# Decode stage: four tiles for the cached memory's keys and values, two of them in the mixer's tile of transposed rows, and its steps laid evenly

**Profile.** The page is one execution under the profiler, slowest core; times in us unless marked ns, Lnnn a source line. Parts: engine busy times, 40 slices in busy tenths (PEclk is TensorE's granted clock), DMA queues, the critical chain, the costliest instruction groups (busy, mean ns, idle before and its releaser), DMA issues.

```text
span 2417.1 us, 40261 instructions; the slowest of 8 cores (2395.2 to 2417.1 us)
## 1 busy us (share of the span) xinstructions
PE 2340.3 (97%) x13638; PEld 1096.0 (45%) x13638; DVE 1238.9 (51%) x2483; ACT 1019.5 (42%) x2163; POOL 198.9 (8%) x475
## 2 busy tenths in 40 slices
PE   5999998999999999999999999999999999999998
PEld 2444443444444444444444444444444444444443
DVE  3443435654754665375533376546546753754343
ACT  4131235543662663365223275355525632743111
POOL 1011100010011001000101000100100010000000
PEclk9999998999999999999999999999999999999999
DMA  8989888786678668668997364853856566457541
GB/s 167 226 194 204 267 237 220 229 272 169 226 225 257 209 179 276 226 178 252 253 257 250 139 227 170 292 192 136 279 187 226 185 207 238 158 177 257 200 159 73
DMA packets 94744, 512.20 MB, mean 212 GB/s; under 512 B 14176, under 2 KB 14592, under 8 KB 53776
## 3 DMA queue, kind: packets, MB, share of 16 engines
q1 hardware_dynamic: 81584, 427.14, 51.9%
q0 software_dynamic: 7632, 47.32, 12.6%
q10 hardware_dynamic: 5328, 35.17, 4.2%
HBM read 483.61 MB, written 93.20 MB: 239 GB/s over the span
## 4 chain that ended last, share of the span: by engine, by line
PE 89%; DMA 4%; DVE 3%; ACT 2%; issue 2%; POOL 0%; DVEq 0%; ACTq 0%; SPq 0%; POOLq 0%
PE ps L710 46%; PE ps L766 19%; PE ps L871 6%; PE ps L754 5%; PE ps L846 5%; PE psT L692 2%; DMA ring<-scr_ff 2%; PE psT L905 2%; DMA xsb<-x_prompt 1%; PE ps L920 1%; PE ps L888 1%; ACT arena L1233 1%; PE ps L867 1%; DMA arena<-mem_kT 1%; PE ps L723 0%
## 5 line engine op out<-in xcount | busy, mean ns | idle before, releaser
L710 PE MATMUL ps<-xF,ring 128*128 128x512 bf16 x5280 | 1206.8, 381 | 3.2 <-DVE xF L1395 1.6
L710 PEld LDWEIGHTS ps<-xF,ring 128*128 128x128 bf16 x5280 | 503.6, 98 | 600.7 <-issue 35.8
L766 PE MATMUL ps<-ring,gT 128*128 128x512 bf16 x2068 | 472.1, 381 | 13.7 <-DMA ring<-scr_ff 12.2
L1159 ACT ACTIVATE tb<-ps 128x512 f32<-128x512 f32 x352 | 210.3, 598 | 560.6 <-PE ps L710 547.3
L1459 DVE SCALAR_TENSOR_TENSOR tb<-tb,ps 128x512 f32<-128x512 f32 x352 | 241.1, 685 | 399.7 <-ACT tb L1159 399.2
L1464 DVE TENSOR_TENSOR gT<-tb,ps 128x512 bf16<-128x512 f32 x330 | 227.1, 688 | 191.3 <-PE ps L710 167.1
L766 PEld LDWEIGHTS ps<-ring,gT 128*128 128x128 bf16 x2068 | 197.2, 98 | 246.2 <-issue 26.1
L1139 ACT ACTIVATE junk<-ps 128x1024 bf16<-128x1024 f32 (+1 forms) x96 | 98.3, 1024 | 313.8 <-PE ps L766 199.2
L1233 ACT ACTIVATE arena<-ps,ust 128x256 bf16<-128x256 f32 (+1 forms) x384 | 177.1, 471 | 78.7 <-DVE ust L1533 47.4
L1772 POOL TENSOR_SCALAR stat<-stat 128x1 f32<-128x1 f32 (+1 forms) x199 | 47.7, 240 | 1728.3 <-ACT junk L1139 932.0
L871 PE MATMUL ps<-xM,wmix 128*128 128x512 bf16 x704 | 166.3, 379 | 0.0
(11 more groups left out here) (209 smaller groups left out, 1674.5 us busy)
## 6 DMA issues: line engine op xcount, KB each, us to landing
ring<-scr_ff SPq DMA_DIRECT2D x238, 1024.0 KB, 8.0
xsb<-x_mid SPq DMA_DIRECT2D x96, 512.0 KB, 5.9
xsb<-x_prompt SPq DMA_DIRECT2D x64, 512.0 KB, 8.0
x_mid<-xsb SPq DMA_DIRECT2D x48, 512.0 KB, 8.3
ring<-w_ff POOLq DMA_DIRECT2D x17, 1024.0 KB, 14.2
scr_ff<-ring SPq DMA_DIRECT2D x17, 1024.0 KB, 16.5
scr_ff<-w_ff POOLq DMA_DIRECT2D x17, 1024.0 KB, 12.6
arena<-x_mid SPq DMA_DIRECT2D x32, 512.0 KB, 7.9
```

Of the source, the lines that this page charges most:

```text
L710: m = pe.matmul(ps[:, k, :], lhsT=w[:, kc, c0:c0 + 128], rhs=x[:, kc, :], start=kc == 0, stop=kc == 7)
L766: m = pe.matmul(ps[0:pn, pk + half, :], lhsT=lt, rhs=out_piece(n)[:, fc % 4, half * 512:(half + 1) * 512], start=fc == 0, stop=fc == NFC - 1)
L1159: i = act.activation(out=tb[:, k, :], in_=ps[:, banks_at.get(("g",) + key, 0), :], func=AF.Tanh, scale=0.5)
```

**Starting point.**

| | before |
|---|---|
| time, median of 3 runs | 2415.26 us (2413.67 to 2768.48) |
| profiled execution, its own time | 2418.6 us |
| span of the profiled slowest core | 2417.1 us (cores 2395.2 to 2417.1) |
| TensorE busy | 2340.3 us, 97% |
| VectorE, ScalarE, GpSimd busy | 51%, 42%, 8% |
| chain that ended last | PE 89%, DMA 4%, DVE 3%, ACT 2% |
| of it, DMA `arena<-mem_kT` | 1% |
| decode steps 11 to 22 on TensorE | 1222.4 to 1286.5 us |
| DMA share, 1240 to 1260 and 1260 to 1280 us | 1.02 and 0.97 |

**Computes.**

```python
def mem_attend(q, mk, mv):          # decode: q (128,1,4,64), mk and mv (128,256,4,64)
    s = jnp.einsum('bthd,bmhd->bhtm', q, mk).astype(jnp.float32) * (HEAD_DIM ** -0.5)
    p = jax.nn.softmax(s, axis=-1)
    o = jnp.einsum('bhtm,bmhd->bthd', p.astype(mv.dtype), mv)
    return o.reshape(q.shape[0], q.shape[1], Q_MEM)

    # in decoder_layer, for the decode rows
    xn = rms_norm(x, lp['ln_mix_pre'])
    q_swa, k_swa, v_swa, q_mem, x_rnn, g_rnn = jnp.split(xn @ lp['w_in'], IN_SPLITS, axis=-1)
    o_swa, nk, nv = swa_sample(q_swa, k_swa, v_swa, swa_cache[0], swa_cache[1], lp['swa_sinks'])
    o_mem = mem_attend(q_mem.reshape(B, T, MEM_HEADS, HEAD_DIM), mk, mv)
```

**Modification.** The groups get four buffers instead of two: two in `arena` as before, and the two halves of `xM` (columns 256 to 511 and 0 to 255). Group g of the keys and group g of the values use buffer g. Keys 0 are now loaded once tile 3's last projection has read `xM`, keys 1 where keys 0 were, keys 2 where keys 1 were, keys 3 in step 3, and values g in step 12 + g, as soon as keys g have been read. In `plan`, steps 12, 13, 19, 20 and 21 lose their larger weights (2.0 or 1.5) and weigh 1.0 like the others. The matmuls of the stage, their number and their shapes are unchanged.

```diff
@@ -134,21 +134,16 @@
 RG_LAST = 28 + 25
 
 
-S_WIDE = {12: 2.0, 13: 1.5, 19: 1.5, 20: 2.0, 21: 1.5}
 CACHE_COPY_AT = [(9, "g", 0, 12), (10, "g", 0, 12)]
 
 
 def weight(ev):
-    return S_WIDE.get(ev[1], 1.0) if ev[0] == "S" else {"op": 1.0, "P": 0.8, "U": 0.5}[ev[0]]
+    return {"op": 1.0, "P": 0.8, "U": 0.5, "S": 1.0}[ev[0]]
 
 
 PRE_LOAD = (4, 6, 8, 16)
 PRE_SQ = (10, 12, 14, 20)
 PRE_XN = (12, 14, 16)
-
-
-def mb(g):
-    return (g + 1) % 2
 
 
 def turns(ev):
@@ -388,7 +383,7 @@
 
     KTs = ab(0, 1040).rearrange("p (b k) -> p b k", b=DB)
     Vs = ab(1040, 1024).rearrange("p (b f) -> p b f", b=DB)
-    MB = [ab(2064 + i * 1024, 1024) for i in range(2)]
+    MB = [xM[:, :, 256:512]] + [ab(c0, 1024).rearrange("p (r k) -> p r k", r=8) for c0 in (3088, 2064)] + [xM[:, :, 0:256]]
     Ps = ab(4112, 260).rearrange("p (g k) -> p g k", g=4)
     PTs = ab(4372, 256).rearrange("p (g k) -> p g k", g=4)
     Pm = ab(4628, 512).rearrange("p (g k) -> p g k", g=4)
@@ -436,7 +431,7 @@
     wmix_cast = [sig("wmix_cast%d" % k) for k in range(2)]
     wmix_in = [sig("wmix_in%d" % k) for k in range(3)]
     s_in = [sig("s_in%d" % i) for i in range(5)]
-    mb_in = [sig("mb_in%d" % i) for i in range(2)]
+    mb_in = [sig("mb_in%d" % i) for i in range(4)]
     small_out = [sig("small_out%d" % i) for i in range(12)]
     ss_done = sig("ss_done")
     v_done = sig("v_done")
@@ -1014,8 +1009,8 @@
                 if g == 0:
                     for b in SB:
                         bk.take(pe, b, (s_act, "mexp"))
-                mb_in[mb(g)].wait_ge(pe, ("k", g))
-                mk = MB[mb(g)].rearrange("p (c i k) -> p c i k", c=2, i=4)
+                mb_in[g].wait_ge(pe, ("k", g))
+                mk = MB[g].rearrange("p (c i) k -> p c i k", c=2)
                 for i in range(4):
                     for cm in range(2):
                         m = pe.matmul(ps[32 * i:32 * i + 32, SB[g // 2], (g % 2) * 256:(g % 2 + 1) * 256], lhsT=QMB[:, cm, 4 * g + i, :],
@@ -1046,8 +1041,8 @@
                 if g == 0:
                     s_act.wait_ge(pe, "mpt")
                     bk.take(pe, OB, (s_dve, ("om", 1)))
-                mb_in[mb(g)].wait_ge(pe, ("v", g))
-                mvv = MB[mb(g)].rearrange("p (m i f) -> p m i f", m=2, i=4)
+                mb_in[g].wait_ge(pe, ("v", g))
+                mvv = MB[g].rearrange("p (m i) f -> p m i f", m=2)
                 for i in range(4):
                     for cm in range(2):
                         c0 = ((4 * g + i) * 2 + cm) * 2
@@ -1787,12 +1782,16 @@
         for k in range(NPIECE):
             cast_points[1 + k // 3, *(("u", 0, 9), ("o", 0, 1), ("o", 1, 1))[k % 3]] = k
 
+        def load_mem(kv, g):
+            src = (mem_kT if kv == "k" else mem_vp)[g].rearrange("p (r k) -> p r k", r=8)
+            mb_in[g].then_inc(pool.dma_start(out=MB[g], in_=src), (kv, g), 16)
+
         def sample_early(k):
             if k == 0:
                 pv_mm.wait_ge(pool, (3, 11))
                 u_step.wait_ge(pool, (3, 1, 3))
                 hist.wait_ge(pool, ("x", 4))
-                mb_in[mb(0)].then_inc(pool.dma_start(out=MB[mb(0)], in_=mem_kT[0]), ("k", 0), 16)
+                load_mem("k", 1)
             elif k == 8:
                 out_mm.wait_ge(pool, ("post", 1, 3, 3))
                 s_in[0].then_inc(pool.dma_start(out=KTs[:, :, 0:128], in_=swa_kT.rearrange("p (b k) -> p b k", b=DB)), "kT", 16)
@@ -1805,7 +1804,7 @@
                 rg_dve.wait_ge(pool, ("o", 3, 1))
                 pt_done.wait_ge(pool, (3, 11))
                 s_in[1].then_inc(pool.dma_start(out=Vs, in_=swa_vp.rearrange("p (b k) -> p b k", b=DB)), "v", 16)
-                mb_in[mb(1)].then_inc(pool.dma_start(out=MB[mb(1)], in_=mem_kT[1]), ("k", 1), 16)
+                load_mem("k", 2)
                 pool.memset(QB, 0.0)
                 pool.memset(QMB, 0.0)
                 pool.memset(ones16[0:1, :], 1.0)
@@ -1815,18 +1814,13 @@
                 i = pool.affine_select(out=Dm[0:DB, :], in_=Dn[0:DB, :], pattern=[[-1, DB], [0, 32]], compare_op=ALU.is_equal, fill=0.0,
                                        base=0, channel_multiplier=1)
                 s_pool.then_inc(i, "zero")
-            elif k in (12, 13):
+            elif k == 3:
+                s_mm.wait_ge(pool, ("p", 2))
+                load_mem("k", 3)
+            elif k in (12, 13, 14, 15):
                 g = k - 12
                 s_mm.wait_ge(pool, ("mk", g))
-                mb_in[mb(g)].then_inc(pool.dma_start(out=MB[mb(g)], in_=mem_kT[g + 2]), ("k", g + 2), 16)
-            elif k in (15, 16):
-                g = k - 15
-                s_mm.wait_ge(pool, ("mk", g + 2))
-                mb_in[mb(g)].then_inc(pool.dma_start(out=MB[mb(g)], in_=mem_vp[g]), ("v", g), 16)
-            elif k in (20, 21):
-                g = k - 20
-                s_mm.wait_ge(pool, ("mpv", g))
-                mb_in[mb(g)].then_inc(pool.dma_start(out=MB[mb(g)], in_=mem_vp[g + 2]), ("v", g + 2), 16)
+                load_mem("v", g)
 
         pool.memset(neg_half[:], -0.5)
         i = pool.memset(tb[:, 0, :], 1.0)
@@ -1902,6 +1896,9 @@
                     for i in range(2):
                         mi_scr[i].wait_ge(pool, "in")
                         wmix_cast[i].then_inc(pool.dma_start(out=wmix[:, i * 4096:(i + 1) * 4096], in_=w_mo[i]), ("out", MIX_ORDER[0]), 16)
+                elif ev == ("U", 3, 1):
+                    proj_mm.wait_ge(pool, (("g", 1), 3))
+                    load_mem("k", 0)
                 elif ev[0] == "U" and ev[2] == RG_LAST:
                     t = ev[1]
                     if t < NTILES - 1:
```

**Forecast.** TensorE, 97% busy, was taken to bound the kernel: 8.0 + 1.4 + 2.4 = 11.8 us removable, less 2 to 3 us given back, leaves about 9 us, so 2415 - 9 = 2406 us, range 2399 to 2417 us.

**Outcome.** About level: a run takes 0.42% more time than it did.

| | before | changed |
|---|---|---|
| time, median of 20 runs | 2413.14 us | 2423.47 us |
| ratio, with its 95% interval | | 1.0042 (1.0026 to 1.0059) |
| profiled execution, its own time | 2418.6 us | 2419.01 us |
| spans of the eight cores in it | 2395.2 to 2417.1 us | 2400.9 to 2417.5 us |
| DMA packets on the profiled core | 94744 | 98328 |

The forecast was 2406 us (2399 to 2417), a small gain; the change costs 0.4% (0.3 to 0.6%). The two profiled executions are nearly equal in their slowest core, so the loss has to be sought in the stage itself and over all eight cores, not in the two spans.

A forecast was written before the change was run, and what follows sets the result against it.

The forecast's parts named there:

- The bound and the size of the two stops: Decode stage: TensorE, 97% busy, waits 2.84 us for keys group 2 and 5.12 us for values group 3, 8.0 us removable.
- some 4 us of clock: FFN matmuls right after the decode stage's two waits run slower, 1.4 us after the first and 2.4 us after the second.
- Every values load has seven to eight steps to land: Decode stage with four buffers: values loads get seven to eight steps to land, so the 5.12 us values wait goes.
- The 2 to 3 us given back: Deducted from the 11.8 us for a shorter wait on last values or a ring piece, and for realigned small waits.
- The way to the other side: Decode stage: packed values loads delay a ring piece; a 12.0 us wait plus some 4 us clock loss, about 2420 us.
- 11.8 us: Decode stage: the most the change can remove, 8.0 us of TensorE waits plus 1.4 and 2.4 us of clock loss.

**Why the prediction was wrong.**

**The bound and the size of the two stops: right.** TensorE was taken as the limit, and its two stops in the decode stage, 2.84 us for keys and 5.12 us for values, with some 4 us of clock behind them, as what four buffers could remove. The stop for the keys went on every core. With all four values groups in 4 KB pieces of `arena` the stop for the values went too, on all eight cores, and 48 FFN matmuls behind it took 10.52 us, the full clock.

**"Every values load has seven to eight steps to land": wrong, and this is the step that failed.** The step took it that with seven to eight steps from issue to use each values load would be there in time. In the kernel before such a load landed in 11 us. In the changed kernel the last load had 31 us and took 42.5. I had read in the diff that two of the buffers are column halves of `xM` and did not ask what that makes of a transfer. **The main cause of the loss is this: a load into such a half is written in 512 byte pieces instead of 4 KB ones, and among the large packets of the weights' loads it gets too little of the full DMA engines.** In the first 29 us the values' queue moved 0.77 MB in 1100 packets at 20.1% of the engines' time; with the same issue times and 4 KB pieces it moved 2.10 MB in 576 packets at 43.7%. TensorE's wait for values 3 is 9.9 to 13.8 us on each core, more than both old stops together, and zero when only the destination of values 0 and 3 is changed. What that is worth shows in the medians of the faster and the slower core of each pair, each against the kernel before on the same chip:

| | faster core | slower core | ratio, slowest of eight |
|---|---|---|---|
| changed kernel | +4.7 us | +7.7 us | 1.0031 (1.0001 to 1.0061) |
| values all in 4 KB pieces | -4.9 us | -3.0 us | 1.0023 (0.9999 to 1.0046) |
| first keys load issued near 1140 us instead of 1005 us | +6.2 us | +5.6 us | 1.0023 (1.0009 to 1.0037) |
| both | -7.0 us | -5.3 us | 0.9974 (0.9963 to 0.9985) |

The first and the last row are from one chip, the two between from another. With the values in 4 KB pieces a core is 10 to 11 us faster (first row to second), and 11 to 13 us where keys 0 are late as well (third row to last); both comparisons cross the two chips. The small pieces are not slow by themselves: a keys load in 512 byte pieces, issued while the DMA engines were 7 to 16% busy, landed in 5.7 to 7.8 us.

**The 2 to 3 us given back for a shorter wait on the last values or on a weights piece: too small, and for the wrong reason.** The packing of four loads into four steps was named as the cost. The values themselves are not late by it: packed loads in 4 KB pieces landed after 13.1 to 17.3 us on the slowest core of that run, and nobody waited for them. Its price, if it is one, stands behind the stage: a store of rows beside them landed after 32.4 us instead of 26.7, the loads of rows behind it were issued later, and TensorE stopped 5.4 us for what ScalarE made of them. Laying the steps evenly only decides how much of a slow load is hidden: with the larger weights of five steps put back and the slow loads kept, the wait was 4.0 to 10.4 us on seven cores and gone on one, and the ratio to the kernel before 0.9990 (0.9977 to 1.0002).

**The way to the other side: half right.** It was that the packed values loads hold up a weights piece, 12 us and 4 us of clock, for about 2420 us. The kernel did come out at 2423 us, and a weights piece was held up, but by another load and in another place: that of keys 0 into its half of `xM`, which the change issues at 1005 us, 220 us ahead of its use. While it runs, weights pieces land after up to 17.9 us (median of a core) instead of at most 9.4 with that load issued late, and some cores wait up to 8.1 us near 1035 us. On the typical core this is the smaller part: with the values in 4 KB pieces, keys 0 late brings another 2 us by the medians above. But it falls on slower cores of the pairs only, on 8 of the 12 seen, and so it moves the metric, which is the slowest of eight, by more: with the values in 4 KB pieces alone, the ratio was 1.0023 (0.9999 to 1.0046), with keys 0 issued late as well 0.9974 (0.9963 to 0.9985), an interval that doesn't touch the other, though on another chip. By the ratio neither edit alone is clear of both measurements of the changed kernel; only both together are. What the early load costs by itself is not shown: with keys 0 late alone the ratio was 1.0023 (1.0009 to 1.0037), which overlaps both intervals of the changed kernel. It hurts with even steps and not with the larger weights put back, where it was issued at about the same time: in the 8 us ahead of it the DMA engines were 53 to 72% busy in the changed kernel and 7 to 16% with the larger weights, and it landed after 11.3 to 17.3 us and 5.7 to 7.8 us. That it must meet other traffic to hold up a weights piece is an argument from these numbers.

**The sum.** 11.8 us were to be won and 9 to be kept. With both losses taken away the kernel is 6.3 us faster than before on the same chip (2405.7 against 2412.0 us), and the faster core of each pair 7.0 us. That 2405.7 us lies at the forecast of 2406 us is luck: it holds for another kernel, and the kernel before took 2412.0 us there, where the forecast set out from 2415. At least a part of the rest is lost in the new stop behind the stage, where TensorE waits 1.4 to 5.7 us for ScalarE's normalised rows on the eight cores of the profiled execution.

**What to carry to other kernels.**

Free space on chip is not all alike as a target of a transfer: see how many pieces its shape makes of one, and beside full-rate traffic expect the small pieces to land late by far more than their bytes say. A load's landing time in the profile belongs to its shape and its neighbours, so a sum that keeps the time and changes the shape needs a look at the packets first. A transfer issued "as early as it can be" isn't free either; one that is needed 220 us later can be put where no weights are awaited, or where the engines stand idle. On a metric of the slowest of eight cores a wait that one core in three shows can outweigh its share of the typical core's time, when it strikes the cores that are behind already. And a load that is made faster takes its share from its neighbours: look at what else lands later.

**What the runs showed of the hardware.**

- Two queues on full DMA engines shared them packet for packet: in 8 us 489 packets of one beside 491 of 512 bytes gave 2.07 against 0.25 MB, and 230 beside 231 of mostly 4 KB gave 1.12 against 0.82 MB.
- A 512 KB load in 512 byte pieces landed in 5.7 to 7.8 us where the engines had been 7 to 16% busy ahead of it, in 11.3 to 17.3 us where they had been 53 to 72% busy, and a values load took up to 45.2 us in the changed kernel's decode stage.
- The slowdown spreads within a queue: in the changed kernel the two loads into `arena`, in 4 KB pieces, landed no sooner than 28 us after issue either on core 4. They stood behind the small-packet load of values 0 on the same queue, of which all 491 packets from 1240 to 1248 us were small ones (0.25 MB).
- A wait for a weights piece between 404 and 413 us, far from the change, of 7.5 to 14.0 us, is in the profiled execution of every kernel on one to three cores, before as after. In that of the kernel before, the three cores that have it (11.6 to 12.4 us) are the slowest three of the eight, at 2414.6 to 2417.1 us. Such a wait is as long as the whole effect looked for, and falls on other cores in each execution. The medians of the faster and slower cores beside the slowest of eight made the effect readable.
